# Ten places for gathered expert rows, in a decoder layer whose working arena shrinks from fourteen tiles to ten

## The chip, the cores and the metric

One core of a Trainium2 chip runs the whole kernel. The metric is the device time of one execution in microseconds (us); of the kernel before three runs are known. Engines are called PE (TensorE), DVE (VectorE), ACT (ScalarE), POOL (GpSimd) and SP (SyncE) in the profile.

## The reference

One layer over 1024 tokens of width 1024, in float32: a mixer (sliding-window attention on eight heads beside a gated DeltaNet on four heads of width 128, chunked by 64), an output projection, a layer norm, then PEER, a retrieval of single-neuron experts, and a second layer norm. PEER is where the bytes are:

```python
q = (xb @ w_query).reshape(L, PEER_HEADS, 2, PEER_QUERY_DIM // 2)
s = jnp.einsum('lhpd,hpkd->lhpk', q, sub_keys)       # 8 heads, 2 sides, 128 keys
vals, idx = lax.top_k(s, K)                          # K = 16
cand = (vals[..., 0, :, None] + vals[..., 1, None, :]).reshape(L, PEER_HEADS, K * K)
cidx = (idx[..., 0, :, None] * PEER_N_KEYS + idx[..., 1, None, :]).reshape(L, PEER_HEADS, K * K)
best, pos = lax.top_k(cand, K)
expert = jnp.take_along_axis(cidx, pos, axis=-1)
gate = jax.nn.softmax(best, axis=-1)
u = expert_u[expert]; v = expert_v[expert]
h = jax.nn.gelu(jnp.einsum('ld,lhkd->lhk', xb, u), approximate=False)
return jnp.einsum('lhk,lhkd->ld', (h * gate), v)
```

Each token picks 8 x 16 = 128 experts, and each expert has a row u and a row v of 1024 numbers. A block of 128 tokens therefore reads 128 x 128 x 8 KB from memory, and the eight blocks read 1024 times 1 MB.

## The kernel before

The sequence is cut into eight blocks of 128 tokens (n = 0 to 7). Block n goes through a front (rotary positions, attention, convolution taps), the DeltaNet (powers of a triangular matrix, merges, two state steps), the output projection and norm, and then the choice of experts in four steps, one for each pair of heads (i = 0 to 3).

**Gathers and the ring.** The rows u and v of one expert lie side by side, 8 KB. Slot j of a block (0 to 127) is one gather: POOL issues an indirect DMA that brings one row for each of the 128 partitions into a place of `ring`, 8 KB wide. There are `RING = 9` places. Gather j may be issued when slot j-9 has been added (`added.at(n, j - RING + 1)`), and gathers 0, 32, 64 and 96 of a block also wait for the list of their pair of heads (`staged`). DVE multiplies the u half with the tokens and sums (line 1811), ACT applies gelu and the gate and makes a small diagonal matrix (lines 1300 to 1307), PE multiplies the v half by it into `expert_sum` (line 987) and counts the slot as added. Slots are handled in pairs (2q, 2q+1).

**The order of work.** Every engine's program is written out by hand. Named marks ("rope", "scores", "pow2", "out0", "top0", "sel0", "pick0" and so on) stand in the same order in the programs of DVE, ACT and PE, and at each mark an engine does the slots that a table gives it. From "rope" to "pick0" of block n those are 49 pairs of block n-1 (`EARLIER`); from "top1" to "pick3" they are the first 15 pairs of block n itself (`OWN`). PE is one pair behind the others. "top" and "more" are the lists of sixteen best keys, "sel" the sixteen best of 256 candidates, "pick" the experts' numbers; "pick0" ends with the list that lets the first gathers of the block go.

**Weights.** SP streams the weights of each block in chunks of 1 MB (half chunks after block 0) into two chunk tiles; during "top1" to "pick3" the input projection of two coming blocks is computed from such chunks (`pass_steps`). In block 0 the ring's places serve as landing places of the first chunks too: `EARLY = 2 + RING * 2 * D // (KT * W)`, eleven.

**The arena.** One tensor of 14 tiles of 128 x 512 holds what lives within a block: rotary temporaries, scores, the DeltaNet's matrices, queries, key scores, candidates (one tile), the one-hot products (two tiles), and lists for all eight heads (`best`, `top`). Tiles beyond 14 are laid into `conv`. All engines order their use of a tile by semaphores that count steps of a block.

Of the kernel before, what the change touches and what calls it, by code (L numbers as in the profile page):

```python
# [25 lines left out]
AX = mybir.AxisListType  # L26
F32, I32, U32 = mybir.dt.float32, mybir.dt.int32, mybir.dt.uint32

P = 128
# [9 lines left out]
PH, KEYS, TOPK = 8, 128, 16  # L39
LISTS = 2 * PH  # L40
SLOTS = PH * TOPK
# [6 lines left out]
OUT_CHUNKS = D // W  # L48
Q_CHUNKS = LISTS * P // W
CHUNKS = IN_CHUNKS + OUT_CHUNKS + Q_CHUNKS  # L50
RING = 9
PAIRS = SLOTS // 2
SPAN = P // 2
PART = SLOTS // 4
# [137 lines left out]
def build(nc, io):  # L192
    ctx = ExitStack()
    with ctx:
# [14 lines left out]
        C = {k: const[:, a:b] for k, (a, b) in CONSTS.items()}  # L209
# [35 lines left out]
        gate_used = sb("gate_used", SLOTS)  # L245
        expert_used = sb("expert_used", SLOTS, U32)
        small = sb("small", 216)
        tiles = 14
        arena = sb("arena", tiles * 512)
        gate = sb("gate", SLOTS)  # L250
        h_raw = sb("h_raw", SLOTS)
# [2 lines left out]
        def tile(i, k=1):  # L254

            return arena[:, i * 512:(i + k) * 512] if i < tiles else conv[:, (i - tiles) * 512:(i - tiles + k) * 512]
# [7 lines left out]
        def over_cols(ap, k):  # L264

            return ap.unsqueeze(2).to_broadcast([P, ap.shape[1], k])

        def over_heads(ap, h):

            return ap.unsqueeze(1).to_broadcast([P, h, ap.shape[1]])  # L270
# [132 lines left out]
            return gathered[(n * SLOTS + j) % RING], 16 * ((n * SLOTS + j) // RING + 1)  # L403


        A_T = 10
        A_QT = 8
        A_P, A_PT = 0, 4
        A_ATT = 2
# [3 lines left out]
        def z_of(m):  # L413
            return z_odd[:, :] if m % 2 and m > 1 else z[:, :]

        A_SQ = 12
        A_UG, A_EG, A_DD, A_DI, A_DT, A_A, A_NT, A_R, A_N2, A_N2T, A_N4, A_KDEC, A_QKT, A_QDT = range(tiles)
        A_E32, A_E64 = A_UG, A_NT
        vb, kbg = o_cat[:, 512:1024], oT[:, 512:1024]
        A_N4T, A_N8 = tiles + 1, tiles + 2  # L420
        A_Z, A_TT, A_U, A_WT, A_VN = A_N2, A_N2T, A_N4, A_N4T, A_N8
        A_N, A_O = A_UG, A_DD

        A_QP, A_S, A_CAND, A_HOT, A_BEST = 0, 4, 8, 9, 11
        best = [arena[:, (A_BEST * 512 + i * LISTS * TOPK):(A_BEST * 512 + (i + 1) * LISTS * TOPK)] for i in range(3)]
        best_v, best_i, best_if = best[0], best[1].bitcast(U32), best[2]
        top = [arena[:, A_BEST * 512 + 3 * LISTS * TOPK + i * SLOTS:A_BEST * 512 + 3 * LISTS * TOPK + (i + 1) * SLOTS] for i in range(6)]
        top_v, top_p, pos_hi, pos_lo, pos_u, pos_v = top[0], top[1].bitcast(U32), top[2], top[3], top[4].bitcast(U32), top[5].bitcast(U32)

        rot = arena[:, A_T * 512 + 1280:A_T * 512 + 1920].rearrange("p (h c) -> p h c", c=HD)  # L430
# [912 lines left out]
        def _(dve):  # L1343
# [3 lines left out]
            def then(n, ins):  # L1347

                steps[0] += 1
                ins.then_inc(dve_done.sem, 1)  # L1350
                dve.wait_ge(*dve_done.at(n, steps[0]))
# [81 lines left out]

            bv = best_v.rearrange("p (h s k) -> p h s k", s=2, k=TOPK)
            bi = best_if.rearrange("p (h s k) -> p h s k", s=2, k=TOPK)
            hot = arena[:, A_HOT * 512:(A_HOT + 2) * 512].rearrange("p (h k i) -> p h k i", h=4, k=TOPK)
            tv = top_v.rearrange("p (h k) -> p h k", h=PH)
            gt = gate[:, :].rearrange("p (h k) -> p h k", h=PH)

            def sixteen_best(n, values, numbers, sources, k, half_way):  # L1440


                lists = [(slice((k + i) * TOPK, (k + i) * TOPK + 8), slice((k + i) * TOPK + 8, (k + i + 1) * TOPK), source)
                         for i, source in enumerate(sources)]

                def maxima(part):
                    for one in lists:
                        ins = dve.max(values[:, one[part]], one[2])  # L1448
                    then(n, ins)
                    alone(dve)  # L1450

                alone(dve)
                maxima(0)
                for a, b, source in lists:
                    dve.max_index(numbers[:, a], values[:, a], source)
                for a, b, source in lists:
                    ins = dve.match_replace(source, values[:, a], source, LOWEST)
                then(n, ins)
                half_way()
                alone(dve)  # L1460
                maxima(1)
                for a, b, source in lists:
                    ins = dve.max_index(numbers[:, b], values[:, b], source)
                return ins
# [162 lines left out]
            def mix(n, mark, turn_over):  # L1627
# [103 lines left out]
                mark("qu0")  # L1731
                for i in range(4):
                    dve.wait_ge(*key_scores_c.at(n, i + 1))
                    then(n, sixteen_best(n, best_v, best_i, [arena[:, A_S * 512 + l * KEYS:A_S * 512 + (l + 1) * KEYS] for l in range(4 * i, 4 * i + 4)], 4 * i,
                                         lambda: mark(f"top{i}")))
                    keys_of = slice(4 * i * TOPK, 4 * (i + 1) * TOPK)
                    dve.tensor_copy(best_if[:, keys_of], best_i[:, keys_of])
                    mark(f"more{i}")
                    pair = (2 * i, 2 * i + 1)
                    cands = [arena[:, A_CAND * 512 + h % 2 * 256:A_CAND * 512 + (h % 2 + 1) * 256] for h in pair]  # L1740
                    for h, cd in zip(pair, cands):
                        ins = tt(cd.rearrange("p (a b) -> p a b", a=TOPK), bv[:, h, 0, :].unsqueeze(2).to_broadcast([P, TOPK, TOPK]),
                                 bv[:, h, 1, :].unsqueeze(1).to_broadcast([P, TOPK, TOPK]), ALU.add)
                    then(n, ins)
                    then(n, sixteen_best(n, top_v, top_p, cands, 2 * i, lambda: mark(f"sel{i}")))
                    if i in (0, 3):
                        hs = slice(0, 2) if i == 0 else slice(2, PH)
                        tt(gt[:, hs], tv[:, hs], tv[:, hs, 0:1].to_broadcast([P, hs.stop - hs.start, TOPK]), ALU.subtract).then_inc(best_sub.sem, 1)
                    mark(f"rest{i}")

                    two = slice(2 * i * TOPK, 2 * (i + 1) * TOPK)
                    ts(pos_u[:, two], top_p[:, two], 4, None, ALU.logical_shift_right)
                    then(n, ts(pos_v[:, two], top_p[:, two], TOPK - 1, None, ALU.bitwise_and))
                    dve.tensor_copy(pos_hi[:, two], pos_u[:, two])
                    then(n, dve.tensor_copy(pos_lo[:, two], pos_v[:, two]))
                    sides = [(side, h) for side in range(2) for h in pair]
                    for side, h in sides:
                        ph = (pos_hi, pos_lo)[side][:, h * TOPK:(h + 1) * TOPK]
                        ins = tt(hot[:, 2 * side + h % 2], over_heads(C["iota"], TOPK), over_cols(ph, TOPK), ALU.is_equal)
                    then(n, ins)  # L1760
                    for side, h in sides:
                        ins = tt(hot[:, 2 * side + h % 2], hot[:, 2 * side + h % 2], bi[:, h, side, :].unsqueeze(1).to_broadcast([P, TOPK, TOPK]), ALU.mult)
                    then(n, ins)
                    for side, pos_s in enumerate((pos_hi, pos_lo)):
                        ins = dve.tensor_reduce(pos_s[:, two], hot[:, 2 * side:2 * side + 2].rearrange("p h k i -> p (h k) i"), AX.X, ALU.add)
                    then(n, ins)
                    ins = stt(out=pos_hi[:, two], in0=pos_hi[:, two], scalar=float(KEYS), in1=pos_lo[:, two], op0=ALU.mult, op1=ALU.add)
                    then(n, ins)
                    by_pair(expert_used, pos_hi, i * PART, (i + 1) * PART).then_inc(staged.sem, 1)
                    mark(f"pick{i}")  # L1770
                    if i == 0:
                        weights_out(n, 1, slice(0, 2))
                        turn_over(n)
                weights_out(n, 2, slice(2, PH))
                by_pair(gate_used, gate, PART, SLOTS).then_inc(late_gates.sem, 1)

            def weights_out(n, part, hs):

# [3 lines left out]
                tt(gt[:, hs], gt[:, hs], over_cols(col(S_GR + hs.start, hs.stop - hs.start), TOPK), ALU.mult).then_inc(gates_out.sem, 1)  # L1782
                dve.wait_ge(*gates_out.at(n, part))

            def by_pair(dst, src, first, last):

                to = dst[:, first:last].rearrange("p (m c) -> p m c", c=2)
                of = src[:, first:last].rearrange("p (m s) -> p m s", s=2)
                for s in range(2):
                    for c in range(2):  # L1790
                        ins = dve.tensor_copy(to[s * SPAN:(s + 1) * SPAN, :, c], of[c * SPAN:(c + 1) * SPAN, :, s])
                return ins

            def stage_rows(n):

                by_pair(gate_used, gate, 0, PART)
                dve.wait_ge(*sums_read.at(n, 0))
                for s in range(2):
                    for c in range(2):
                        ins = dve.tensor_copy(x_pair[s * SPAN:(s + 1) * SPAN, c * D:(c + 1) * D], x1[c * SPAN:(c + 1) * SPAN, :])  # L1800
                ins.then_inc(rows_staged.sem, 1)
# [114 lines left out]
```

## Time and profile before

| What | Value |
|---|---|
| Runs | 3149.57 us median of 3 (3149.21 to 3156.84) |
| Profiled execution, its own time | 3151.72 us |
| Its span in the trace | 3149.9 us |
| PE matmul, busy | 2396.8 us (76%) |
| DVE busy | 2236.3 us (71%) |
| ACT busy | 1142.6 us (36%) |
| POOL busy | 1179.5 us (37%) |
| DMA traffic | 1235.90 MB, mean 392 GB/s |
| Gathers, share of 16 DMA engines | 1073.81 MB, 83.0% |
| Weights and tokens (SP's queue) | 154.32 MB, 12.6% |
| TensorE clock granted, mean | 0.868 |

Busy time is the time in which an engine has an instruction in work; the span runs from the first instruction to the last. DMA shares are the mean busy share of the 16 DMA engines; a share can read slightly over 1, since packets overlap a little in the records.

### The profile page before, as it was taken

The page shows a single profiled execution, that of the slowest core. Times are in us where ns is not written, and L with a number is a line of the kernel's source. Part 1 is how long each engine was busy: PE and PEld are TensorE (multiplying, and loading weights), DVE is VectorE, ACT ScalarE, POOL GpSimd, SP SyncE. Part 2 cuts the span into 40 slices and gives each one's busy share as a digit, 9 for nine tenths or more (in the row PEclk, how much of TensorE's full clock was granted, in tenths as well). Part 3 has the DMA queues.
Part 4 walks back from the last instruction along what each step waited for, and adds up shares of the span by engine and source line. Part 5 has one row for each costly group of instructions (what it writes and reads, how often), then busy time and mean ns, then how long its engine had stood idle before and what let it go on. Part 6 is the DMA issues. An engine that isn't in the chain of part 4 may idle for free.

```text
span 3149.9 us, 37857 instructions
## 1 busy us (share of the span) xinstructions
PE 2396.8 (76%) x11858; PEld 1342.0 (43%) x11858; DVE 2236.3 (71%) x5609; ACT 1142.6 (36%) x3500; POOL 1179.5 (37%) x1028
## 2 busy tenths in 40 slices
PE   8897878867788677887879787886778677766554
PEld 7683435424356343543446443552435334341111
DVE  4388666886579766797568965698657976588444
ACT  4123533244323533235332353325433263322222
POOL 0033442344423444234532444324442345424442
PEclk9898898979899897988988898897988889886776
DMA  8189999999999999999999999999999999989997
GB/s 344 41 337 411 420 411 404 396 400 420 416 409 406 412 408 420 392 393 416 421 412 399 412 420 417 401 401 406 420 404 404 410 406 420 419 346 371 421 422 305
DMA packets 189000, 1235.90 MB, mean 392 GB/s; under 512 B 21752, under 2 KB 21880, under 8 KB 54656
## 3 DMA queue, kind: packets, MB, share of 16 engines
q0 software_dynamic: 147456, 1073.81, 83.0%
q1 hardware_dynamic: 39168, 154.32, 12.6%
q10 hardware_dynamic: 2176, 5.36, 0.4%
q8 instruction: 95, 1.56, 0.2%
q14 instruction: 105, 0.86, 0.1%
HBM read 1229.21 MB, written 4.19 MB: 392 GB/s over the span
## 4 chain that ended last, share of the span: by engine, by line
PE 40%; DVE 26%; DMA 19%; ACT 8%; issue 6%; POOL 0%; ACTq 0%; DVEq 0%; POOLq 0%; SPq 0%
DMA ring<-in_uv,expert_used 18%; PE expert_sum L987 17%; DVE ring L1811 11%; PE bank L610 10%; PE bank L591 3%; PE bank L599 2%; PE bank L617 2%; ACT diag L1307 2%; DVE arena L1448 1%; DVE conv L1468 1%; DMA chunk<-in_weights 1%; PE bank L622 1%; ACT h_raw L1300 1%; PE bank L947 1%; PE bank L900 1%
## 5 line engine op out<-in xcount | busy, mean ns | idle before, releaser
L537 POOL DMA_INDIRECT ring<-in_uv,expert_used x1024 | 1179.2, 1152 | 1938.0 <-PE expert_sum L987 1455.8
L987 PE MATMUL expert_sum<-ring,diag 128*64 128x512 f32 x4096 | 1204.3, 717 | 650.1 <-ACT diag L1307 648.8
L1811 DVE CUSTOM_DVE_ANT_0 ring<-ring,x_pair 128x1024 f32<-128x1024 f32 x1024 | 1226.7, 1223 | 465.4 <-DMA ring<-in_uv,expert_used 460.4
L987 PEld LDWEIGHTS expert_sum<-ring,diag 128*64 128x64 f32 x4096 | 310.7, 155 | 1286.7 <-issue 1271.4
L1300 ACT ACTIVATE h_raw<-h_raw 128x2 f32<-128x2 f32 x512 | 104.4, 204 | 1422.9 <-DVE h_raw L1811 1422.2
L1307 ACT ACTIVATE diag<-const,h_raw 128x64 f32<-128x64 f32 x1024 | 292.7, 333 | 0.0
L1303 ACT ACTIVATE h_raw<-h_raw,gate_used 128x1 f32<-128x1 f32 x1024 | 245.7, 287 | 16.7
L610 PEld LDWEIGHTS bank<-oT,chunk 128*128 128x128 f32 x1344 | 152.7, 192 | 22.7 <-issue 22.7
L610 PE MATMUL bank<-oT,chunk 128*128 128x128 f32 x1344 | 158.6, 277 | 0.0
L1448 DVE MAX8 arena<-arena 128x8 f32<-128x128 f32 (+1 forms) x384 | 103.7, 326 | 51.1 <-ACT arena L1258 45.9
L599 PE MATMUL bank<-chunk,oT 128*128 128x256 f32 x464 | 112.0, 393 | 0.7 <-ACT oT L1237 0.7
L599 PEld LDWEIGHTS bank<-chunk,oT 128*128 128x128 f32 x464 | 86.7, 193 | 40.3 <-issue 28.4
L610 PEld LDWEIGHTS bank<-o_cat,chunk 128*128 128x128 f32 x768 | 92.6, 200 | 21.1 <-issue 20.7
L617 PEld LDWEIGHTS bank<-arena 128*128 128x128 f32 x640 | 79.1, 199 | 42.7 <-issue 39.2
L1254 ACT COPY arena<-bank 128x512 f32<-128x512 f32 x32 | 18.8, 586 | 216.3 <-PE bank L610 216.3
L610 PE MATMUL bank<-o_cat,chunk 128*128 128x128 f32 x768 | 97.1, 287 | 0.1
L1300 ACT ACT_TABLE_LOAD x72 | 92.4, 1283 | 3.0 <-DVE h_raw L1811 1.8
L617 PE MATMUL bank<-arena 128*128 128x128 f32 x640 | 88.9, 290 | 2.0 <-ACT arena L1216 0.6
L1811 DVE DVE_READ_ACCUMULATOR2_ANT h_raw<- 128x1 f32 x1024 | 84.1, 82 | 0.0
L591 PE MATMUL bank<-chunk,o_cat 128*128 128x256 f32 x320 | 76.1, 391 | 4.2 <-DMA chunk<-in_weights 4.1
L1468 DVE SCALAR_TENSOR_TENSOR conv<-conv_in,conv_w,conv 128x128 f32<-128x128 f32 x288 | 77.8, 345 | 0.0
L610 PEld LDWEIGHTS bank<-xT_even,chunk 128*128 128x128 f32 x576 | 69.2, 200 | 14.3 <-issue 14.3
(275 smaller groups left out, 2685.2 us busy)
## 6 DMA issues: line engine op xcount, KB each, us to landing
chunk<-in_weights SPq DMA_DIRECT2D x228, 512.0 KB, 9.6
ring<-in_weights SPq DMA_DIRECT2D x17, 1024.0 KB, 20.7
ring<-in_uv,expert_used POOLq DMA_INDIRECT x1024, 13.1
chunk<-in_weights SPq DMA_DIRECT2D x4, 1024.0 KB, 19.7
x<-in_x SPq DMA_DIRECT2D x8, 512.0 KB, 14.1
out<-oT ACTq DMA_DIRECT2D x8, 512.0 KB, 9.1
o_cat<-in_xT SPq DMA_DIRECT2D x7, 512.0 KB, 13.2
xT_even<-in_xT SPq DMA_DIRECT2D x4, 512.0 KB, 9.2
```

Source lines behind the costliest of these rows:

```text
L537: pool.indirect_dma_start(out=place(n, j), out_offset=None, in_=io["uv"], in_offset=bass.IndirectOffsetOnAxis(ap=expert_used[:, j:j + 1], ...
L591: mm = pe.matmul(out, act[:, k, :], w[:, k % 4, :], start=(k == 0), stop=(k == KT - 1))
L599: mm = pe.matmul(out, act[:, k, :], w[:, k % 4, :], start=(k == ks[0]), stop=(k == ks[-1]))
L610: mm = pe.matmul(out, w[:, k % 4, i * P:(i + 1) * P], act[:, k, :], start=(k == 0), stop=(k == KT - 1))
L617: mm = pe.matmul(out[:, hs], lhsT[:, hs], rhs[:, hs], start=True, stop=True)
L987: mm = pe.matmul(expert_sum[i][c * SPAN:(c + 1) * SPAN, :], diag[:, (j % DIAGS) * SPAN:(j % DIAGS + 1) * SPAN], place(n, j)[:, D + i * 512 ...
L1300: act.activation(h_raw[:, pair[0]:pair[1] + 1], h_raw[:, pair[0]:pair[1] + 1], ACT.Gelu).then_inc(gelued.sem, 1)
L1303: act.activation(h_raw[:, j:j + 1], h_raw[:, j:j + 1], ACT.Copy, scale=gate_used[:, j:j + 1]).then_inc(weighted.sem, 1)
L1307: act.activation(diag[:, (j % DIAGS) * SPAN:(j % DIAGS + 1) * SPAN], C["halves"], ACT.Copy, scale=h_raw[:, j:j + 1]).then_inc(diag_ready.s ...
L1448: ins = dve.max(values[:, one[part]], one[2])
L1468: stt(out=convo[:, t, :], in0=conv3[n % 2][:, t, k:k + P], scalar=conv_w[:, t * TAPS + k:t * TAPS + k + 1], in1=convo[:, t, :], op0=ALU.mu ...
L1811: dve.tensor_tensor_reduce(u, u, x_pair[:, (j % 2) * D:(j % 2 + 1) * D], 1.0, 0.0, ALU.mult, ALU.add, h_raw[:, j:j + 1]).then_inc(dotted.s ...
```

## The change

`RING` becomes 10. The four tiles of 2 KB per partition that the arena gives up are the 8 KB of the tenth place. To fit in ten tiles, the DeltaNet's results are written over operands that have been read (`A_N2` over `A_DI`, `A_N4` over `A_DD`, `A_QKT` over `A_DT`, `A_QDT` in `conv`), the rotary temporaries and squares move down, and the lists of best keys and of best candidates are kept for one pair of heads and written anew for each. The one-hot products go over the key scores of the pair and over the candidates. The gate's subtraction of the maximum, which was done for heads 0 and 1 and then for 2 to 7 together, is done for each pair. `EARLY`, worked out from `RING`, becomes twelve. No wait is added or taken away.

```diff
-RING = 9
+RING = 10
...
-        tiles = 14
+        tiles = 10
...
-        A_T = 10
+        A_T = 4
...
-        A_SQ = 12
-        A_UG, A_EG, A_DD, A_DI, A_DT, A_A, A_NT, A_R, A_N2, A_N2T, A_N4, A_KDEC, A_QKT, A_QDT = range(tiles)
+        A_SQ = 8
+        A_UG, A_EG, A_DD, A_DI, A_DT, A_A, A_NT, A_R, A_N2T, A_KDEC = range(tiles)
+        A_N2, A_N4, A_QKT, A_QDT = A_DI, A_DD, A_DT, tiles
...
-        A_QP, A_S, A_CAND, A_HOT, A_BEST = 0, 4, 8, 9, 11
-        best = [arena[:, (A_BEST * 512 + i * LISTS * TOPK):(A_BEST * 512 + (i + 1) * LISTS * TOPK)] for i in range(3)]
+        A_QP, A_S, A_CAND, A_BEST = 0, 4, 8, 9
+        best = [arena[:, A_BEST * 512 + i * 4 * TOPK:A_BEST * 512 + (i + 1) * 4 * TOPK] for i in range(3)]
...
-                    if i in (0, 3):
-                        hs = slice(0, 2) if i == 0 else slice(2, PH)
-                        tt(gt[:, hs], tv[:, hs], tv[:, hs, 0:1].to_broadcast([P, hs.stop - hs.start, TOPK]), ALU.subtract).then_inc(best_sub.sem, 1)
+                    ins = tt(gt[:, 2 * i:2 * i + 2], tv, tv[:, :, 0:1].to_broadcast([P, 2, TOPK]), ALU.subtract)
+                    if i in (0, 3):
+                        ins.then_inc(best_sub.sem, 1)
...
-                    two = slice(2 * i * TOPK, 2 * (i + 1) * TOPK)
-                    ts(pos_u[:, two], top_p[:, two], 4, None, ALU.logical_shift_right)
+                    ts(pos_u, top_p, 4, None, ALU.logical_shift_right)
...
+                    hot = [tile(t).rearrange("p (h k i) -> p h k i", h=2, k=TOPK) for t in (A_S + i, A_CAND)]
...
-                        ins = tt(hot[:, 2 * side + h % 2], over_heads(C["iota"], TOPK), over_cols(ph, TOPK), ALU.is_equal)
+                        ins = tt(hot[side][:, h], over_heads(C["iota"], TOPK), over_cols(ph, TOPK), ALU.is_equal)
...
-                    by_pair(expert_used, pos_hi, i * PART, (i + 1) * PART).then_inc(staged.sem, 1)
+                    by_pair(expert_used[:, i * PART:(i + 1) * PART], pos_hi).then_inc(staged.sem, 1)
```

## Rows read from the trace of the kernel before

**Rows 1.** The page: DMA engines' busy tenths in 40 slices of the span, packets and bytes.

```profile
DMA  8189999999999999999999999999999999989997
DMA packets 189000, 1235.90 MB, mean 392 GB/s; under 512 B 21752, under 2 KB 21880, under 8 KB 54656
```

**Rows 2.** Windows of six stages: after the first number, the columns of the head row.

```profile
core 0: us, PE busy (x) PEld busy (x) DVE busy (x) ACT busy (x) POOL busy (x), PEclk, DMA share, GB/s
0.00:69.00 69.00, 58.54 (x377) 51.62 (x378) 34.26 (x98) 33.34 (x70) 0.20 (x4) 0.98 0.96 390
69.00:175.00 106.00, 96.05 (x589) 76.60 (x588) 47.38 (x140) 21.35 (x34) 4.30 (x4) 0.92 0.13 44
580.00:650.00 70.00, 59.24 (x265) 35.86 (x265) 65.58 (x213) 21.11 (x79) 24.24 (x24) 0.94 1.00 402
1150.00:1200.00 50.00, 38.65 (x177) 19.39 (x177) 28.84 (x54) 17.07 (x59) 26.34 (x20) 0.95 1.01 421
2790.00:2895.00 105.00, 57.38 (x154) 15.81 (x152) 96.99 (x307) 26.77 (x91) 36.74 (x34) 0.67 0.93 356
3125.00:3150.00 25.00, 8.07 (x18) 1.70 (x16) 11.91 (x22) 5.38 (x14) 0.00 (x0) 0.57 0.13 54
```

**Rows 3.** Windows of the ten stretches in blocks 0 to 6, same columns.

```profile
461.00:471.00 10.00, 10.00 (x39) 4.07 (x36) 6.29 (x12) 3.97 (x16) 3.99 (x4) 0.84 0.88 350
661.00:673.00 12.00, 12.00 (x50) 6.14 (x47) 11.86 (x32) 5.24 (x19) 5.14 (x4) 0.81 0.82 301
1035.00:1045.00 10.00, 9.60 (x41) 4.45 (x40) 9.86 (x30) 3.54 (x14) 4.38 (x3) 0.87 0.96 369
1117.00:1127.00 10.00, 10.00 (x58) 6.64 (x56) 6.21 (x11) 5.73 (x19) 4.96 (x4) 0.87 0.90 346
1409.00:1419.00 10.00, 10.00 (x39) 4.33 (x38) 9.86 (x29) 4.02 (x16) 4.24 (x3) 0.79 0.79 305
1582.00:1592.00 10.00, 10.00 (x42) 4.50 (x40) 5.20 (x11) 2.95 (x12) 5.61 (x5) 0.91 0.96 385
1784.00:1794.00 10.00, 9.90 (x44) 4.78 (x42) 9.96 (x26) 4.09 (x16) 5.85 (x5) 0.94 0.99 388
2154.00:2164.00 10.00, 10.00 (x39) 4.69 (x39) 9.86 (x30) 4.62 (x18) 4.45 (x4) 0.84 0.81 313
2326.00:2336.00 10.00, 10.00 (x42) 4.69 (x40) 4.68 (x8) 2.81 (x11) 4.30 (x4) 0.91 0.77 290
2528.00:2538.00 10.00, 10.00 (x38) 4.20 (x36) 9.86 (x28) 3.97 (x16) 3.81 (x4) 0.77 0.79 309
```

**Rows 4.** Timeline, block 1: start, us, instruction, idle before it and what ended it.

```profile
...
654.49 1.05 POOL L537 DMA_INDIRECT ring<-in_uv,expert_used  x1 [0.30 <-issue]
...
666.04 3.23 DVE L1468 SCALAR_TENSOR_TENSOR conv<-conv_in,conv_w,conv 128x128 f32<-128x128 f32 x12
...
666.95 1.04 POOL L537 DMA_INDIRECT ring<-in_uv,expert_used  x1 [11.41 <-PE expert_sum L987]
...
668.30 2.93 POOL L537 DMA_INDIRECT ring<-in_uv,expert_used  x1 [0.30 <-issue]
...
```

**Rows 5.** Waits of POOL: us in total, times, longest.

```profile
POOL ring L537 <- PE expert_sum L987: 1455.8, 416, 15.0
POOL ring L537 <- DVE expert_used L1791: 270.9, 8, 169.1
```

**Rows 6.** Windows at the first and last of seven changes of block, columns as before.

```profile
545.00:555.00 10.00, 9.68 (x77) 8.02 (x78) 6.30 (x18) 3.96 (x10) 4.27 (x5) 1.00 0.81 263
2780.00:2790.00 10.00, 10.00 (x78) 7.85 (x74) 7.83 (x22) 3.94 (x9) 3.05 (x3) 1.00 0.56 205
```

**Rows 7.** Instructions of line 1748: min, median, max ns; first and last start.

```profile
L1748 DVE TENSOR_TENSOR gate<-arena x16: 191/226/259, 162.7 to 2880.3; 128x32 f32<-128x32 f32 x8, 128x96 f32<-128x96 f32 x8
```

**Rows 8.** Gathers (line 537), 550 to 2786 us: who waited for one, us, times.

```profile
  DVE ring L1811: 280.4, 231
```

**Rows 9.** Waits of PE for weight chunks, 190 to 3125 us: us, times, longest.

```profile
PE bank L591 <- DMA chunk<-in_weights: 4.1, 2, 2.6
```

More of the change, by code:

```diff
@@ L422, in build @@
         A_N, A_O = A_UG, A_DD
-        A_QP, A_S, A_CAND, A_HOT, A_BEST = 0, 4, 8, 9, 11
-        best = [arena[:, (A_BEST * 512 + i * LISTS * TOPK):(A_BEST * 512 + (i + 1) * LISTS * TOPK)] for i in range(3)]
+        A_QP, A_S, A_CAND, A_BEST = 0, 4, 8, 9
+        best = [arena[:, A_BEST * 512 + i * 4 * TOPK:A_BEST * 512 + (i + 1) * 4 * TOPK] for i in range(3)]
         best_v, best_i, best_if = best[0], best[1].bitcast(U32), best[2]
-        top = [arena[:, A_BEST * 512 + 3 * LISTS * TOPK + i * SLOTS:A_BEST * 512 + 3 * LISTS * TOPK + (i + 1) * SLOTS] for i in range(6)]
+        top = [arena[:, A_BEST * 512 + 12 * TOPK + i * PART:A_BEST * 512 + 12 * TOPK + (i + 1) * PART] for i in range(6)]
         top_v, top_p, pos_hi, pos_lo, pos_u, pos_v = top[0], top[1].bitcast(U32), top[2], top[3], top[4].bitcast(U32), top[5].bitcast(U32)
@@ L1435, in _ @@
             bi = best_if.rearrange("p (h s k) -> p h s k", s=2, k=TOPK)
-            hot = arena[:, A_HOT * 512:(A_HOT + 2) * 512].rearrange("p (h k i) -> p h k i", h=4, k=TOPK)
-            tv = top_v.rearrange("p (h k) -> p h k", h=PH)
+            tv = top_v.rearrange("p (h k) -> p h k", h=2)
             gt = gate[:, :].rearrange("p (h k) -> p h k", h=PH)
@@ L1733, in mix @@
                     dve.wait_ge(*key_scores_c.at(n, i + 1))
-                    then(n, sixteen_best(n, best_v, best_i, [arena[:, A_S * 512 + l * KEYS:A_S * 512 + (l + 1) * KEYS] for l in range(4 * i, 4 * i + 4)], 4 * i,
+                    then(n, sixteen_best(n, best_v, best_i, [arena[:, A_S * 512 + l * KEYS:A_S * 512 + (l + 1) * KEYS] for l in range(4 * i, 4 * i + 4)], 0,
                                          lambda: mark(f"top{i}")))
-                    keys_of = slice(4 * i * TOPK, 4 * (i + 1) * TOPK)
-                    dve.tensor_copy(best_if[:, keys_of], best_i[:, keys_of])
+                    dve.tensor_copy(best_if[:, :], best_i[:, :])
                     mark(f"more{i}")
-                    pair = (2 * i, 2 * i + 1)
-                    cands = [arena[:, A_CAND * 512 + h % 2 * 256:A_CAND * 512 + (h % 2 + 1) * 256] for h in pair]
-                    for h, cd in zip(pair, cands):
+                    cands = [arena[:, A_CAND * 512 + h * 256:A_CAND * 512 + (h + 1) * 256] for h in range(2)]
+                    for h, cd in enumerate(cands):
                         ins = tt(cd.rearrange("p (a b) -> p a b", a=TOPK), bv[:, h, 0, :].unsqueeze(2).to_broadcast([P, TOPK, TOPK]),
@@ L1744, in mix @@
                     then(n, ins)
-                    then(n, sixteen_best(n, top_v, top_p, cands, 2 * i, lambda: mark(f"sel{i}")))
+                    then(n, sixteen_best(n, top_v, top_p, cands, 0, lambda: mark(f"sel{i}")))
+                    ins = tt(gt[:, 2 * i:2 * i + 2], tv, tv[:, :, 0:1].to_broadcast([P, 2, TOPK]), ALU.subtract)
                     if i in (0, 3):
-                        hs = slice(0, 2) if i == 0 else slice(2, PH)
-                        tt(gt[:, hs], tv[:, hs], tv[:, hs, 0:1].to_broadcast([P, hs.stop - hs.start, TOPK]), ALU.subtract).then_inc(best_sub.sem, 1)
+                        ins.then_inc(best_sub.sem, 1)
@@ L1749, in mix @@
                     mark(f"rest{i}")
-                    two = slice(2 * i * TOPK, 2 * (i + 1) * TOPK)
-                    ts(pos_u[:, two], top_p[:, two], 4, None, ALU.logical_shift_right)
[L1753 to L1756, printed above, removed]
+                    ts(pos_u, top_p, 4, None, ALU.logical_shift_right)
@@ L1757, in mix @@
+                    then(n, ts(pos_v, top_p, TOPK - 1, None, ALU.bitwise_and))
+                    dve.tensor_copy(pos_hi, pos_u)
+                    then(n, dve.tensor_copy(pos_lo, pos_v))
+                    hot = [tile(t).rearrange("p (h k i) -> p h k i", h=2, k=TOPK) for t in (A_S + i, A_CAND)]
+                    sides = [(side, h) for side in range(2) for h in range(2)]
                     for side, h in sides:
                         ph = (pos_hi, pos_lo)[side][:, h * TOPK:(h + 1) * TOPK]
-                        ins = tt(hot[:, 2 * side + h % 2], over_heads(C["iota"], TOPK), over_cols(ph, TOPK), ALU.is_equal)
+                        ins = tt(hot[side][:, h], over_heads(C["iota"], TOPK), over_cols(ph, TOPK), ALU.is_equal)
@@ L1760, in mix @@
                     then(n, ins)
                     for side, h in sides:
-                        ins = tt(hot[:, 2 * side + h % 2], hot[:, 2 * side + h % 2], bi[:, h, side, :].unsqueeze(1).to_broadcast([P, TOPK, TOPK]), ALU.mult)
+                        ins = tt(hot[side][:, h], hot[side][:, h], bi[:, h, side, :].unsqueeze(1).to_broadcast([P, TOPK, TOPK]), ALU.mult)
                     then(n, ins)
                     for side, pos_s in enumerate((pos_hi, pos_lo)):
-                        ins = dve.tensor_reduce(pos_s[:, two], hot[:, 2 * side:2 * side + 2].rearrange("p h k i -> p (h k) i"), AX.X, ALU.add)
+                        ins = dve.tensor_reduce(pos_s, hot[side].rearrange("p h k i -> p (h k) i"), AX.X, ALU.add)
@@ L1766, in mix @@
                     then(n, ins)
-                    ins = stt(out=pos_hi[:, two], in0=pos_hi[:, two], scalar=float(KEYS), in1=pos_lo[:, two], op0=ALU.mult, op1=ALU.add)
+                    ins = stt(out=pos_hi, in0=pos_hi, scalar=float(KEYS), in1=pos_lo, op0=ALU.mult, op1=ALU.add)
                     then(n, ins)
-                    by_pair(expert_used, pos_hi, i * PART, (i + 1) * PART).then_inc(staged.sem, 1)
+                    by_pair(expert_used[:, i * PART:(i + 1) * PART], pos_hi).then_inc(staged.sem, 1)
@@ L1774, in mix @@
                 weights_out(n, 2, slice(2, PH))
-                by_pair(gate_used, gate, PART, SLOTS).then_inc(late_gates.sem, 1)
+                by_pair(gate_used[:, PART:SLOTS], gate[:, PART:SLOTS]).then_inc(late_gates.sem, 1)
             def weights_out(n, part, hs):
@@ L1783, in weights_out, with by_pair @@
                 dve.wait_ge(*gates_out.at(n, part))
-            def by_pair(dst, src, first, last):
-                to = dst[:, first:last].rearrange("p (m c) -> p m c", c=2)
-                of = src[:, first:last].rearrange("p (m s) -> p m s", s=2)
+            def by_pair(dst, src):
+                to = dst.rearrange("p (m c) -> p m c", c=2)
+                of = src.rearrange("p (m s) -> p m s", s=2)
                 for s in range(2):
@@ L1794, in stage_rows @@
             def stage_rows(n):
-                by_pair(gate_used, gate, 0, PART)
+                by_pair(gate_used[:, 0:PART], gate[:, 0:PART])
                 dve.wait_ge(*sums_read.at(n, 0))
```

## The prediction

> **What bounds the kernel now.** I read the page's table of slices first, for the engine that is never free. No compute engine is (the table of the profile above). The DMA row is different: from the third slice to the last but one almost every slice is at 9 tenths or more, and the program moves 1235.90 MB [rows 1]. The windows then give the rate behind those digits. In a stretch where only gathers run the 16 DMA engines stand at a share of 1.01 and 421 GB/s [rows 2]; 1.01 is therefore what "full" reads as here. At 421 GB/s the bytes alone need 1235.9/421 = 2936 us. So the kernel is a DMA stream with holes, and a change that moves no byte can only gain by closing holes.
>
> Where are the holes? Each is the missing share times its width. Start: 69 x 0.05 + 106 x 0.88 = 97 us, while the first block has no experts chosen yet. End: 25 x 0.88 = 22 us, the last sums and the store [rows 2]. Between them I went through the trace in stretches of 50 us, looked closer at each that read under 1.01, and asked for what GpSimd waited in it. There are three kinds.
>
> *No place in the ring.* Ten stretches in blocks 0 to 6, with 0.13, 0.19, 0.05, 0.11, 0.22, 0.05, 0.02, 0.20, 0.24 and 0.22 missing over 10 us each (the second 12 us): 10 x 1.24 + 12 x 0.19 = 14.7 us [rows 3]. In the second of them GpSimd ends a gather at 655.5 us and issues the next at 666.95, after 11.41 us of waiting for TensorE to add the rows of an older slot [rows 4]. Over the whole run this wait comes 416 times and lasts 15 us at most [rows 5]; mostly it costs nothing, since enough gathers are under way, and only in these ten places do they run out.
>
> *No experts known yet.* At the seven changes of block GpSimd waits for VectorE's first list (8 waits with the start's, [rows 5]). The seven windows of 10 us have 0.20, 0.06, 0.27, 0.03, 0.22, 0.12 and 0.45 missing, together 13.5 us (first and last of seven: [rows 6]).
>
> *VectorE is late in block 7.* From 2790 to 2895 us VectorE is busy 97 of 105 us and DMA lacks 0.08: 8.4 us [rows 2]. There is no next block whose weights could fill the time. In the same phase of the other blocks VectorE is as busy (65.58 of 70 us) and DMA still reads 1.00 [rows 2], for the weights fill it.
>
> **The change part by part.** *The tenth place.* A gather is 128 rows of 8 KB, 1.049 MB, 2.49 us of the DMA engines at 421 GB/s. Slot j now waits for slot j-10 to be added, not j-9. Slots are added in pairs (2q, 2q+1); with nine places the even slot 2q waits for pair q-5 and the odd one for pair q-4. With ten both wait for q-5: an even slot goes no earlier, an odd one by a whole pair. The hole at 666.95 is slot 37 of block 1, an odd one (its POOL instruction is the 38th of the block): it would have gone right behind slot 36, at about 655.8 us, and its 2.49 us of transfer lies just where 2.28 us are missing. All ten holes are between 0.2 and 2.4 us, under one gather. What is late next is slot 38, which still issues at 666.95; since that is when the traffic restarted before, the hole is bridged and not moved. I take 13 of the 14.7 us. The rest I leave for cases such as 668.30, where the next gather's instruction took 2.93 us and not 0.94 [rows 4], a tail of 2.0 us that no place cures. Bounds: 0 (everything is given back later) and 14.7.
>
> In block 7 VectorE goes on at its own pace, so over its 105 us exactly one more gather is let through: 2.5 us. Bounds 0 and 8.4.
>
> At the changes of block I take 0. The first gather of a block needs the list, and the list is made after the dots of slot 125 of the block before; those dots come when DMA delivers, and DMA has no hole just before. Bounds 0 and 13.5 us (if the odd slots 125 and 127, now issued a pair earlier, brought the list forward by that much).
>
> *Start.* Twelve early places for weight chunks and not eleven, ten first gathers and not nine. Until 69 us DMA reads 0.96 and loads queue behind each other; then it stands at 0.13 until 175 us because the first block computes [rows 2]. Loads that come sooner or later within that are hidden by it. I take 0; at most the tenth gather, 2.5 us, could be won, and as much lost if the cover were gone.
>
> *VectorE.* The lists keep their sizes; per list the same MAX8, index, one-hot and reduce instructions run over the same elements. Added: the subtraction of the maximum runs for each pair of heads, so four times a block and not twice. Its rows are 191 to 259 ns, the short form 128x32 [rows 7]: two more per block at 0.19 us, 16 x 0.19 = 3.1 us if all of it showed, with 0.07 us less for the last, which shrinks from 128x96 to 128x32. In blocks 0 to 6 it lies under the DMA traffic of the phase that reads 1.00 [rows 2]; if that cover is gone it is paid in the hole behind it, which the tenth place has room for. In block 7 it is not covered: 0.4 us. Bounds 0 and 3.1.
>
> *The arena.* Ten tiles hold what fourteen did: results go where their operand has been read. The diff adds no wait; the order that keeps these writes behind the reads is that of the old semaphores (the inverse's square goes over the decay factors, which VectorE has multiplied in before TensorE can start that square). Engines read and write the same shapes. Cost 0 both ways; a new wait would appear as one that the profile of before does not have.
>
> *Sum.* -13 - 2.5 + 0.4 = -15.1 us. The profiled execution took 3151.72 us (span 3149.9), so 3136.6; it lies 2.15 us above the median of the runs, so 3134.5 us for the median.
>
> **One rule against.** In [rows 4] the gather at 668.30 takes 2.93 us, three times the usual, while VectorE runs twelve convolution taps from 666.04 us on. The Trainium skill says why this could matter (SBUF — State Buffer, section "SBUF: two separate sides"): GpSimd writes a gather's descriptors through a port that VectorE can hold, so the DMA engines starve though nothing blocks them. By that rule the holes are starved descriptors and another place gains nothing; the trace agrees that it happens, but after the 11.41 us of waiting for a place, not instead of it.
>
> **The rivals.** *Starved descriptors.* If what empties the DMA engines is GpSimd's slow instruction, the tenth gather meets it too: 1.99 us of each of ten holes would stay, more than the 14.7 us that there are. Time 3149.6 less nothing: about 3149. For it: the 2.93. Against it: GpSimd is idle for 11.41 us before the hole, time for a gather of any length. Chance 0.04.
>
> *Given back.* DMA gets ahead by 2 us at slot 37, and the same compute is late at slots 67 or 103, or at the change of block, so that the hole opens there. For it: just before the list VectorE has long runs without a gap, and the holes at 1122 and 2331 us show TensorE late in mid-block. Against it: in the six middle blocks VectorE waits 231 times, 280.4 us in all, for a gather to land [rows 8], so it catches up with DMA many times in each block and takes any lead over. Then only block 7's gather is won: 3149.6 - 2.5 + 0.4 = 3147.5. Chance 0.19.
>
> *More than the holes.* The odd slots at a block's end come a pair sooner and half of the 13.5 us goes too: 3134.5 - 6.8 = 3127.7. For it: slot 125 is one that waits for a late pair. Against it: DMA is full then, and a gather issued sooner only queues longer. Chance 0.10.
>
> *Slower: weights crowded out.* The query weights of the next lists come over the same 16 engines. If the extra gather got ahead of a half chunk that TensorE is about to need, the list would come 2.49 us later, and the next block with it. Two such loads in each of seven blocks: 7 x 5.0 = 34.9 us, less 15: 3169. It turns the gain into a loss from one late load per block on (7 x 2.49 = 17.4 us). Against it: between 190 and 3125 us TensorE waits for a chunk twice, 4.1 us [rows 9]. Chance 0.05. The Trainium skill also speaks against it: in "DMA: Bandwidth & Descriptors", section "Queues, rings and completion order", each DMA engine takes turns between queues, so a longer gather queue takes no turn from the weights; by it this rival costs 0, and no run here shows it.
>
> *Forecast.* Chance 0.62, its own range 3130 to 3140.
>
> **How the numbers follow.** Runs of before lie between 3149.21 and 3156.84, so I count under 0.3%, 9.4 us, as no change: faster is below 3140.1. The forecast (nearly all, 0.60) and "more" (0.10) are faster: 0.70. "Given back", "starved" and the forecast's slow end are the same: 0.25. Crowding is slower: 0.05. The range 3127 to 3148 takes in the forecast, "given back" and half of "more"; it leaves out crowding, the other half and ends, less than 2 in 10.
>
> **What would show it.** Right: the windows of [rows 3], found again by slot, read 1.00 or 1.01; GpSimd's wait for TensorE before slot 37 is gone and stands before slot 38; block periods shrink by about 2 us; the 2790 to 2895 phase still lacks share; the windows at the changes of block read as now. Wrong: ring holes of the same size at other slots, wider holes at the changes of block, TensorE waiting for chunks, or VectorE waits on arena tiles that were not there.

## The result, and the profile after

The changed kernel takes 3126.48 us (median of four runs, 3125.45 to 3127.6), the kernel before beside it 3149.39 us: ratio 0.9914, 95% interval 0.9898 to 0.993 (the two medians alone give 0.9927). Medians and ratios here and below leave out three executions in a slower state (4034, 5169 and 5546 us). The profiled execution took 3127.60 us, its span 3125.8 us, 24.1 us less than before. The direction was forecast, the size was not: 3134.5 was the forecast, 3127 to 3148 the range, and the median lies half a microsecond below it.

From the page after, the span, the DMA engines' slices and the two busy queues:

```profile
span 3125.8 us, 37857 instructions
DMA  8189999999999999999999999999999999989997
q0 software_dynamic: 147456, 1073.81, 83.3%
q1 hardware_dynamic: 39168, 154.32, 12.5%
```

And the same two queues of the page before:

```profile
q0 software_dynamic: 147456, 1073.81, 83.0%
q1 hardware_dynamic: 39168, 154.32, 12.6%
```

Packets and bytes are the same to the last one. The time that they kept the 16 engines busy is the share times the span: gathers 0.830 x 3149.9 = 2614.4 us before, 0.833 x 3125.8 = 2603.8 us after. Rounding of the shares makes such a figure good to some 1.6 us, so the small differences are taken from the packet records themselves, whose times sum, over 16 engines, to 2614.0 and 2603.3 us for the gathers and 395.3 and 391.6 us for SP's queue. That is 14.4 us less for the same packets. It is more than half of the 24.1 us, and the prediction had no term for it.

The windows that answer to [rows 3], after: the first at the same place, the second around slot 38 of block 1, where the wait now stands, and three that have holes now:

```profile
461.00:471.00 10.00, 10.00 (x39) 4.32 (x36) 5.88 (x11) 3.77 (x15) 4.14 (x5) 0.85 0.99 401
658.00:670.00 12.00, 12.00 (x50) 5.97 (x50) 11.86 (x33) 4.94 (x19) 5.27 (x5) 0.83 1.01 408
604.00:616.00 12.00, 12.00 (x62) 7.94 (x61) 11.43 (x36) 4.54 (x19) 2.55 (x3) 1.00 0.96 366
1344.00:1354.00 10.00, 10.00 (x54) 6.68 (x51) 9.56 (x30) 4.32 (x19) 2.69 (x3) 1.00 0.92 335
2082.00:2092.00 10.00, 10.00 (x47) 7.28 (x46) 9.50 (x28) 2.61 (x10) 1.88 (x2) 0.83 0.63 235
```

GpSimd's timeline there, and at the largest of the new holes, in block 5:

```profile
...
651.41 1.97 POOL L538 DMA_INDIRECT ring<-in_uv,expert_used  x1 [0.30 <-issue]
663.51 0.94 POOL L538 DMA_INDIRECT ring<-in_uv,expert_used  x1 [10.13 <-PE expert_sum L988]
664.75 0.97 POOL L538 DMA_INDIRECT ring<-in_uv,expert_used  x1 [0.30 <-PE expert_sum L988]
...
```

```profile
...
2079.07 0.93 POOL L538 DMA_INDIRECT ring<-in_uv,expert_used  x1 [0.30 <-issue]
2088.80 0.94 POOL L538 DMA_INDIRECT ring<-in_uv,expert_used  x1 [8.80 <-PE expert_sum L988]
...
```

The gather at 651.41 us is slot 37, right behind slot 36; the wait of 10.13 us stands before slot 38, and the window reads 1.01 where it read 0.82 before [rows 3, 4]. Of the ten stretches only the first still lacks 0.02, that is 0.2 us. New holes stand before slot 20 of blocks 1, 3 and 5, an even slot: 12 x 0.05 + 10 x 0.09 + 10 x 0.38 = 5.3 us. Together 5.5 us in place of 14.7.

GpSimd's waits over the run (answering to [rows 5]), the first and the last of the seven changes of block [rows 6], and three stages [rows 2]:

```profile
POOL ring L538 <- PE expert_sum L988: 1410.5, 402, 17.3
POOL ring L538 <- DVE expert_used L1789: 291.5, 8, 168.2
```

```profile
542.00:552.00 10.00, 10.00 (x80) 8.50 (x80) 8.27 (x26) 5.29 (x13) 2.81 (x3) 1.00 0.75 262
2759.00:2769.00 10.00, 10.00 (x77) 7.87 (x74) 7.67 (x22) 3.96 (x8) 3.17 (x4) 1.00 0.38 136
```

```profile
68.00:174.00 106.00, 95.69 (x593) 76.64 (x592) 47.64 (x140) 21.35 (x34) 4.31 (x4) 0.94 0.14 45
2769.00:2874.00 105.00, 57.24 (x152) 15.97 (x152) 97.45 (x309) 26.68 (x92) 36.38 (x35) 0.69 0.95 367
2874.00:3101.00 227.00, 129.94 (x376) 33.26 (x376) 113.70 (x186) 54.06 (x234) 108.36 (x90) 0.76 1.01 417
```

The changes of block lack 0.26, 0.07, 0.28, 0.13, 0.38, 0.29 and 0.63 of 10 us, 20.4 us where it was 13.5: GpSimd waits longer for the list, 291.5 us and not 270.9. Block 7 lacks 105 x 0.06 = 6.3 us where it was 8.4. Start and end are as they were; the first gather goes at 168.7 us, 0.9 us sooner, which is no more than chance: e1 below starts as the kernel before does, and its first gather goes at 166.9 us.

Three rows answer to [rows 7 to 9]: the subtraction, who waited for gathers between 549 and 2765 us, and TensorE's waits for chunks between 190 and 3100 us.

```profile
L1744 DVE TENSOR_TENSOR gate<-arena x32: 191/193/194, 161.8 to 2858.8; 128x32 f32<-128x32 f32 x32
```

```profile
  DVE ring L1809: 248.4, 208
```

```profile
PE bank L592 <- DMA chunk<-in_weights: 4.9, 2, 3.3
PE bank L611 <- DMA chunk<-in_weights: 0.7, 1, 0.7
```

The subtraction runs 32 times and not 16, VectorE waits 248.4 us for gathers in the middle blocks and not 280.4, and TensorE's waits for weights come to 5.6 us.

Where the rest came from is seen in stretches that the prediction called full. Two of them, 20 to 100 us after the first gather of blocks 2 and 6, where VectorE makes the lists; the kernel before:

```profile
942.00:1022.00 80.00, 70.14 (x456) 48.67 (x456) 74.23 (x243) 27.08 (x92) 27.13 (x25) 0.93 1.01 406
2435.00:2515.00 80.00, 58.05 (x298) 32.89 (x300) 74.45 (x243) 25.66 (x88) 27.41 (x26) 0.86 1.01 410
```

and the kernel after, with a stretch of gathers alone from block 7 as the measure of full speed:

```profile
936.00:1016.00 80.00, 72.50 (x462) 49.41 (x464) 76.18 (x250) 29.21 (x93) 27.64 (x26) 0.93 1.02 418
2416.00:2496.00 80.00, 56.30 (x300) 31.89 (x302) 76.08 (x249) 27.60 (x92) 26.34 (x26) 0.86 1.02 418
2950.00:3000.00 50.00, 29.36 (x84) 7.19 (x80) 24.66 (x40) 11.60 (x50) 24.02 (x20) 0.74 1.01 422
```

The DMA share is 1.01 before and 1.02 after, so by that column nothing was to be had. The last column says 406 and 410 GB/s before, 418 after, and 422 where gathers run alone. A share counts the whole of a packet's record as busy, however long the packet takes.

### The profile page after: what moved, and what is told of

The parts are those of the page before. It is cut to its first block, busy times and chain, and to the rows that moved or that the text cites. A ratio compares the mean times of both kernels' runs of the same rounds, so it can differ in the third digit from the quotient of the medians.

```text
span 3125.8 us, 37857 instructions
## 1 busy us (share of the span) xinstructions
PE 2377.5 (76%) x11858; PEld 1336.4 (43%) x11858; DVE 2235.4 (72%) x5625; ACT 1142.6 (37%) x3500; POOL 1186.3 (38%) x1028
## 4 chain that ended last, share of the span: by engine, by line
PE 35%; DVE 31%; DMA 18%; ACT 8%; issue 6%; POOL 2%; DVEq 0%; POOLq 0%; SPq 0%; ACTq 0%
DMA ring<-in_uv,expert_used 17%; PE expert_sum L988 14%; DVE ring L1809 13%; PE bank L611 9%; PE bank L592 2%; ACT diag L1308 2%; PE bank L600 2%; PE bank L618 2%; POOL ring L538 2%; DVE arena L1448 2%; DVE conv L1468 1%; DMA chunk<-in_weights 1%; DVE arena L1463 1%; DVE arena L1457 1%; DVE arena L1455 1%
## 5 line engine op out<-in xcount | busy, mean ns | idle before, releaser
L988 PE MATMUL expert_sum<-ring,diag 128*64 128x512 f32 x4096 | 1189.4, 709 | 645.7 <-ACT diag L1308 644.6
L592 PE MATMUL bank<-chunk,xT_even 128*128 128x256 f32 x272 | 70.9, 419 | 7.6 <-DMA chunk<-in_weights 7.6
```

The source lines that it names most:

```text
L592: mm = pe.matmul(out, act[:, k, :], w[:, k % 4, :], start=(k == 0), stop=(k == KT - 1))
L988: mm = pe.matmul(expert_sum[i][c * SPAN:(c + 1) * SPAN, :], diag[:, (j % DIAGS) * SPAN:(j % DIAGS + 1) * SPAN], place(n, j)[:, D + i * 512 ...
```

## The experiments

Twelve kernels ran. Each timed one has its ratio to the kernel before on the same chip.

**What made the gain: depth, or something beside it?**

```diff
 e1_arena_nine (against the changed kernel)
-RING = 10
+RING = 9
```

> The changed kernel with nine places: arena of ten tiles, lists for one pair of heads, but the old ring. Theory A (all of the gain is depth, the gathers that may be under way): 3149 us, within 3 us of the kernel before. Theory B (part of the gain is the arena, the start with one more early chunk, or VectorE's lists): clearly under 3149, down to 3126 if the ring did nothing.

3156.52 us against 3154.11 of the kernel before: ratio 1.0006 (0.9994 to 1.0017). Its page, span and gathers:

```profile
span 3148.5 us, 37857 instructions
q0 software_dynamic: 147456, 1073.81, 83.1%
```

```diff
 e2_ten_places_nine_ahead
-                    pool.wait_ge(*added.at(n, j - RING + 1))
+                    pool.wait_ge(*added.at(n, j - RING + 2))
```

> The changed kernel with its ten places, early chunks and arena, but each gather waits for the addition of slot j-9, as with nine places. Theory A (depth): 3149 us again, within 3 us. Theory B (place count, addresses or the early chunks matter by themselves): 3126 us, as changed.

3158.28 us, ratio 1.001 (0.9998 to 1.0022).

```profile
span 3150.4 us, 37857 instructions
q0 software_dynamic: 147456, 1073.81, 83.0%
```

Both are the kernel before again, and so is the gathers' engine time: 2616 and 2615 us. Arena, lists, early chunks and the tenth place as such are worth nothing that can be measured; all of the gain is that a gather may be issued one slot further ahead, and the 11 us of the gathers' engine time go with it. Theory B is out.

**Which slots?** The prediction said that with ten places only odd slots go sooner.

```diff
 e5_odd_slots_only
-                    pool.wait_ge(*added.at(n, j - RING + 1))
+                    pool.wait_ge(*added.at(n, j - RING + 1 + (j % 2 == 0)))
 e6_even_slots_only
+                    pool.wait_ge(*added.at(n, j - RING + 1 + (j % 2 == 1)))
```

> The changed kernel, in which only odd slots use the tenth place: an even slot waits for slot j-9, an odd one for j-10. Pair theory (slots are added in pairs, so the tenth place lets only odd slots go sooner): 3126 us, all of the gain, within 3 us. Rival (each slot gains alike): about half the gain, 3138 us.

3125.14 us, ratio 0.9911 (0.9895 to 0.9927).

> The mirror: only even slots use the tenth place, odd ones wait for slot j-9. Pair theory: nothing gained, 3149 us, as before. Rival (each slot gains alike): about half the gain, 3138 us.

3155.68 us, ratio 1.0002 (0.9987 to 1.0016). The pair theory holds within the noise: odd slots have all of it, even slots nothing.

**How much is a place worth?**

```diff
 e3_ring_eight
-RING = 10
+RING = 8
```

> Arena of ten tiles and eight places. Theory H (only holes with missing DMA share count): each of some ten holes grows by one gather at most, 10 x 2.5 = 25 us, and block 7 loses 2.5: 3175 at most. Theory R (in addition packets run slower while only two or three gathers are under way, at a share that still reads 1.00): more than that, 3185 us or above, and the summed packet time of the gathers (share of the queue times span) rises above the 2614 us of the kernel before.

3219.95 us, ratio 1.0217 (1.0196 to 1.0239).

```profile
span 3215.2 us, 37857 instructions
q0 software_dynamic: 147456, 1073.81, 82.1%
```

The ninth place is worth some 65 us, the tenth 23 (by the medians beside each other) to 28 (by the ratios). The bound by holes, 3175, is passed by 45 us, and the same packets take 0.821 x 3215.2 = 2640 us, 24 more than with nine places. Both sides of theory R's forecast are met. Theory H fails on the holes too: the spans of e3 and e1 differ by 66.7 us, the packets of all queues by 26.5 (from their records), so some 40 us are time in which engines had no packet, where it allowed 27.5.

```diff
 e11_one_kept_ten
-KEPT = (IN_CHUNKS + OUT_CHUNKS + 2, IN_CHUNKS + OUT_CHUNKS + 5)
+KEPT = (IN_CHUNKS + OUT_CHUNKS + 2,)
 e12_one_kept_eleven: the same, and
-RING = 10
+RING = 11
```

> The changed kernel with one kept query chunk and not two: 8 KB free, and 7 MB more of weights, 7.3/421 = 17.4 us of DMA. 3126 + 17 = 3143 us if the stream is all that counts; the base for the next run.

3147.36 us, ratio 0.997 (0.9958 to 0.9982): 0.0056 over the changed kernel's ratio, 17.6 us.

> The same with the free 8 KB as an eleventh place. By the pairs, eleven lets only even slots go a pair sooner, as nine did against eight. Theory R (few gathers under way cost rate): holes and slow packets go on shrinking, 10 to 20 us under the kernel with one kept chunk and ten places. Theory H (only holes at ring waits, some 5 us left, and one gather in block 7): 3 to 8 us under it.

3138.12 us, ratio 0.9952 (0.9938 to 0.9966). By medians the eleventh place is worth 9.2 us, by ratios 5.7, and the intervals overlap: the time lies between the two theories and does not tell them apart. The traces lean to theory R, since the gathers' packets take 7.0 us less than in e11 (2606.6 and 2599.6 us by their records). The place doesn't earn the 7 MB that it costs here.

**Does a DMA engine with work run at one speed?** This is the step on which the forecast's size stood.

```diff
 e4_three_under_way
                     pool.wait_ge(*added.at(n, j - RING + 1))
+                    if n * SLOTS + j >= 3:
+                        pool.wait_ge(*arrived(n, j - 3))
                     gather(n, j)
```

> The changed kernel, with GpSimd also waiting until gather j-3 has landed, so that at most three gathers are under way; ring, work and bytes as changed. Theory R (packets are slower with few gathers under way): in a stretch with gathers alone the share stays near 1.00 while the rate falls well under 417 GB/s per unit of share, and the mean time of the gathers' packets rises. Theory H (a DMA engine with work in its queue runs at one speed): rate divided by share stays at 417 to 421 GB/s, and only the share falls.

3394.54 us (one run). Its page, and three windows at its end, where gathers run alone:

```profile
span 3392.7 us, 37857 instructions
q0 software_dynamic: 147456, 1073.81, 81.6%
```

```profile
3200.00:3250.00 50.00, 25.56 (x68) 5.97 (x64) 21.56 (x36) 9.28 (x40) 22.14 (x18) 0.75 0.95 361
3250.00:3300.00 50.00, 26.94 (x78) 7.00 (x80) 23.43 (x38) 11.61 (x50) 24.26 (x20) 0.73 0.99 397
3300.00:3350.00 50.00, 25.58 (x76) 6.56 (x72) 23.40 (x38) 10.45 (x45) 24.08 (x20) 0.83 0.99 398
```

The share is 0.95 to 0.99 and the rate 361 to 398 GB/s; the row of the changed kernel that has gathers alone was 1.01 and 422. Rate by share is 380 to 402 here and 418 there. The same packets hold the engines for 0.816 x 3392.7 = 2768 us, 165 more; of the 267 us that the span grew, most of the rest is time in which engines had no packet. Theory H is out: where gathers run alone, a share near 1 says that a packet is on each engine, not that it moves at full speed.

```diff
 e8_five_under_way, e9_five_timed, e10_four_under_way: as above with 5, 5 and 4 for 3
```

> The changed kernel with at most five gathers under way. Theory R (packets are slow only while two or three gathers are under way): near the changed kernel, 3126 to 3150 us, with the gathers' packet time back near 2604 to 2620 us. If each further gather under way quickened the packets alike, the loss against three under way would shrink only by half: about 3260 us.

3118.54 us (one run). GpSimd's waits show that it does wait for landings now, and hardly for places:

```profile
POOL ring L540 <- DMA ring<-in_uv,expert_used: 828.0, 521, 5.9
POOL ring L540 <- PE expert_sum L990: 427.2, 128, 12.3
```

> At most four gathers under way. Theory R, by the packets' time as a function of the gathers under way (four cost no more than five): within 20 us of the cap of five, 3120 to 3140 us, packet time of the gathers 2604 to 2625 us. If a loss sets in gradually from five down to three (3394 us): about 3200 us or more.

3120.45 us (one run). Its page, and a window with gathers alone:

```profile
span 3118.6 us, 37857 instructions
q0 software_dynamic: 147456, 1073.81, 83.6%
```

```profile
2900.00:2950.00 50.00, 28.04 (x80) 7.16 (x80) 23.46 (x39) 11.59 (x50) 24.96 (x20) 0.77 1.01 421
```

0.836 x 3118.6 = 2607 us, and 421 GB/s where gathers run alone: by one run each, four under way cost nothing, three cost 270 us. The loss doesn't set in gradually.

> The kernel with at most five gathers under way again, now timed against the kernel before. Its one look was 3118.5 us against 3126.5 of the changed kernel. If a cap keeps gathers from standing ahead of weight chunks, it stays some 6 to 10 us under the changed kernel: 3117 to 3121 us. If that look was chance: 3126 us, ratio to the kernel before about 0.991.

3127.5 us, ratio 0.9916 (0.9903 to 0.9928): the changed kernel's time. The six runs lie between 3123.8 and 3130.8 us; the 3118.5 was one run, on another chip, and a cap gains nothing that can be measured.

**Can the hole at the change of block be closed?**

```diff
 e7_list_before_last_pairs
-    ... top0=1, more0=1, sel0=1, rest0=1, pick0=1,
+    ... top0=1, more0=0, sel0=0, rest0=0, pick0=4,
```

> The changed kernel, with the table of pairs at the marks more0, sel0, rest0, pick0 changed from 1, 1, 1, 1 to 0, 0, 0, 4: the last four pairs of a block come after the first list of the next, which so is ready some 7 us of dots earlier. Theory (the holes at the changes of block, 2.0 windows of 10 us in the changed kernel, 20 us, come from the list's lateness alone): most of them close, 3108 to 3116 us. Rival (places of the old block's last slots are not free yet, or TensorE's order pays for it): 3126 us or more, with GpSimd waiting for TensorE at slot 0 in place of VectorE.

3162.0 us, ratio 1.0029 (1.0017 to 1.0042): 36 us slower than the changed kernel. GpSimd's waits, and its first gather of block 1:

```profile
POOL ring L538 <- PE expert_sum L988: 1589.2, 419, 22.3
POOL ring L538 <- DVE expert_used L1789: 167.7, 1, 167.7
```

```profile
550.74 0.94 POOL L538 DMA_INDIRECT ring<-in_uv,expert_used  x1 [22.21 <-PE expert_sum L988]
...
```

The rival had it, and worse than it said. All waits for a list but the start's are gone; slot 0 waits 22.21 us for TensorE instead. While VectorE makes the list without dots between, the last slots of the old block stay in the ring. The list's place in the order was paying for itself.

## Why the prediction was wrong in size

*Right.* That depth alone acts (e1, e2); that odd slots carry it, by pairs (e5, e6); slot 37, with the wait moved to slot 38 and the hole gone; block 7, 2.5 us forecast, 2.1 measured by share; the start, 0 forecast, 0.9 measured; no new wait for arena tiles, no time for the subtractions (VectorE's busy time is 2235.4 us, before 2236.3). Weights were not crowded out: 5.6 us of TensorE's waits, and the time fell. Starved descriptors are out as well: the holes closed with the place.

*Wrong, the step that failed:* "1.01 is therefore what "full" reads as here", and from it "can only gain by closing holes". The time of the packets themselves was taken as fixed. Holes were measured in the share column alone. In [rows 3] the rate column would have said more: (421 - GB/s)/421 x width over the ten rows is 20.9 us, not 14.7. Even [rows 2] had a stretch with share 1.00 and 402 GB/s beside one with 1.01 and 421; it was read as full and put down to the weights. e4 shows that share and rate part where few gathers are under way, and e3 that a place less costs packet time as well as holes. The term left out is 14.4 us of packet time.

*Two smaller terms off, against each other.* Ring holes: 13 us forecast, 14.7 - 5.5 = 9.2 measured, for new ones opened before slot 20. Changes of block: 0 forecast, 6.9 us given back. So the rival "given back" was partly right too, and "more than the holes" was right in its time (3127.7) but not in its reason: the changes of block did not shrink, they grew.

*The balance,* in us of the span: packet time 10.7 + 3.7, ring holes 9.2, block 7 2.1, start 0.9, changes of block -6.9: 19.7 of 24.1. The other 4.4 lie in the stretches between, whose shares of 1.00 to 1.02 are too coarse to place them. That the time came within half a microsecond of the range is in part luck: the 14.4 us that the sum left out are offset by 10.7 us that the ring holes and the changes of block gave less than forecast.

*What the traces say of the packets.* Nearly all packets take the same time in every kernel; a few take twice as long. The table counts the packet records, 131072 packets of 8 KB for the gathers of a run. "Long" is a packet of over 400 ns, a border chosen for the count:

```
                       before     e1     e2  after     e5    e10     e3     e4
median, ns                312    312    312    312    312    312    312    309
mean of the rest, ns    313.3  313.3  313.4  313.5  313.5  313.2  313.1  312.1
long packets             1773   1969   1899   1033   1034   1423   3294   9486
their mean, ns            657    635    639    709    679    673    632    654
```

What differs is the number of long packets, 1 in 74 before and 1 in 127 after. Their time over 313 ns, divided by 16 engines, is 38 us before and 26 us after, which covers the 10.7 us that the gathers' packets gained. Long packets go with few gathers under way (issued, not yet landed). Between 200 and 3090 us of the kernel before, 4.1% of the packets that start with two or three under way are long, and 0.5% of those with five or more. 20% of the packets start with two or three under way before, some 9% after (there the landings of 103 gathers are estimated from their last packets). This is a coincidence in time in the two traces; e4 makes it a cause for three under way throughout. But with the cap of four a third of the packets also started with three under way, and 1.2% of them were long, where in e4 it is 6.4%. So the count alone is not the cause; nearness to a dry queue may be. What makes a packet long was not tried and stays open.

The Trainium skill has a figure that bears on this: "DMA: Bandwidth & Descriptors", section "Anatomy of one DMA — SWDGE (gpsimd) path", gives some 2.0 us fixed beside the transfer. With 2.49 us per gather an estimate from it is (2.0 + 2.49)/2.49 = 1.8 gathers under way for a full stream. The trace's shortest landing is 5.5 us, which gives 2.2. Both say that three would do; e4 says no (3394 us) and e10 that four do (3120 us).

## What to carry to other kernels

Read the rate column beside the share: a DMA share of 1.00 at 402 GB/s, where 421 occurs, is a stretch with time in it. Where buffers are freed in groups, work out which slots an added place lets go sooner; here a place moved every second slot only. The ninth place was worth some 65 us, the tenth 23 to 28, the eleventh 6 to 9. A hole at a hand-over between blocks is not closed by making the list ready earlier if the work put off for it holds the buffers.

## What the runs showed of the hardware

With at most three 1 MB gathers under way and no other traffic the DMA engines moved 361 to 398 GB/s at a share of 0.95 to 0.99; with four 421 at 1.01. That the edge lies between three and four, and is so sharp (3394 against 3120 us, one run each), was not expected. The packets of 8 KB had a median of 309 to 312 ns in all these kernels; what grew with fewer gathers under way was the number of packets of some 650 ns, from 1033 of 131072 after the change to 9486 with three.
